# A dense matmul with an unused result after each piece of value products in sparse attention

**Profiler page.** One profiled execution on the slowest core, in us unless ns is written; L12 is line 12 of the kernel. 1 busy time (PEld: TensorE's weight loads), 2 busy tenths in 40 slices (PEclk: granted clock), 3 DMA queues, 4 the chain that ended last, 5 costly groups with the idle time before them and its releaser, 6 DMA issues.

```text
span 2421.0 us, 18703 instructions
## 1 busy us (share of the span) xinstructions
PE 1815.2 (75%) x5407; PEld 825.2 (34%) x5407; DVE 1527.2 (63%) x3381; ACT 557.0 (23%) x1702; POOL 720.7 (30%) x612
## 2 busy tenths in 40 slices
PE   6895589893978774867867777775778688687765
PEld 4343446432223222434323332332333233223221
DVE  0343441236989556668488598559559875648976
ACT  0101131001232211223133132214213232213222
POOL 4000000001344432333233345333234434434542
PEclk9997556796998996778978999897899899899988
DMA  9211120402989999999999999999799999999997
GB/s 287 66 51 24 36 50 1 174 0 112 421 350 394 421 419 356 363 388 389 414 397 375 413 421 385 411 394 379 281 398 418 397 389 419 409 421 421 406 390 302
DMA packets 146095, 759.20 MB, mean 314 GB/s; under 512 B 22204, under 2 KB 46664, under 8 KB 63944
## 3 DMA queue, kind: packets, MB, share of 16 engines
q0 software_dynamic: 84480, 608.21, 62.2%
q1 hardware_dynamic: 61512, 149.80, 16.7%
HBM read 752.35 MB, written 5.60 MB: 313 GB/s over the span
## 4 chain that ended last, share of the span: by engine, by line
DMA 23%; PE 20%; DVE 19%; issue 5%; SPq 2%; ACT 1%; POOL 1%; PEldq 1%; DVEq 1%; PEld 0%; ACTq 0%
DMA uv<-in_experts_dram,slots 15%; PE ps L1985 11%; DVE uv L1893 6%; PE ps L529 4%; DVE acc L1907 2%; DMA last_w<-in_odd_w_in_dram 2%; DMA first_w<-in_odd_w_in_dram 2%; DMA last_w<-in_peer_w_q_dram 1%; PE ps L878 1%; PE ps L850 1%; PE ps L689 1%; SPq L1597 1%; DVE route_s L1727 1%; PE ps L366 1%; DMA sample_rows<-in_peer_sub_keys_dram 1%
## 5 line engine op out<-in xcount | busy, mean ns | idle before, releaser
L1875 POOL DMA_INDIRECT uv<-in_experts_dram,slots x576 | 690.1, 1198 | 1640.3 <-PE ps L1985 948.1
L1985 PE MATMUL ps<-uv,diag 128*128 128x512 f32 (+1 forms) x1664 | 891.6, 677 | 260.4 <-ACT diag L1961 195.9
L1893 DVE CUSTOM_DVE_ANT_0 uv<-uv,x 128x1024 f32<-128x1024 f32 x512 | 621.9, 1225 | 363.3 <-DMA uv<-in_experts_dram,slots 284.0
L1985 PEld LDWEIGHTS ps<-uv,diag 128*128 128x128 f32 (+1 forms) x1664 | 314.3, 202 | 751.4 <-issue 450.9
L1939 ACT ACTIVATE gelu<-dot 128x2 f32<-128x2 f32 x288 | 58.6, 203 | 1060.3 <-DVE dot L1893 1060.0
L1907 DVE SCALAR_TENSOR_TENSOR acc<-uv,wgt,acc 128x1024 f32<-128x1024 f32 x155 | 198.8, 1282 | 1.4 <-ACT wgt L1948 1.3
L1948 ACT ACTIVATE wgt<-gate,gelu 128x1 f32<-128x1 f32 x576 | 138.1, 287 | 55.7 <-SPq L2088 23.5
L1961 ACT ACTIVATE diag<-const,wgt 128x128 f32<-128x128 f32 (+1 forms) x416 | 148.6, 386 | 9.4
L1893 DVE CUSTOM_DVE_ANT_0 uv<-uv,xs 128x1024 f32<-128x1024 f32 x64 | 78.0, 1225 | 51.3 <-DMA uv<-in_experts_dram,slots 45.6
L445 PE MATMUL ps<-even_w,xT 128*128 128x512 f32 (+3 forms) x240 | 101.1, 569 | 0.0
L529 PE MATMUL ps<-last_w,xT 128*128 128x512 f32 x160 | 77.9, 631 | 18.7 <-DMA last_w<-in_odd_w_in_dram 14.1
(11 more groups left out here) (435 smaller groups left out, 1909.0 us busy)
## 6 DMA issues: line engine op xcount, KB each, us to landing
sample_cache<-in_cache_dil_kv_dram SPq DMA_DIRECT2D x64, 256.0 KB, 9.5
sample_w_in<-in_odd_w_in_dram SPq DMA_DIRECT2D x12, 1024.0 KB, 10.7
first_w<-in_odd_w_in_dram SPq DMA_DIRECT2D x12, 1024.0 KB, 11.5
last_w<-in_odd_w_in_dram SPq DMA_DIRECT2D x12, 1024.0 KB, 13.5
uv<-in_experts_dram,slots POOLq DMA_INDIRECT x576, 10.9
even_w<-in_even_w_in_dram SPq DMA_DIRECT2D x8, 1024.0 KB, 5.8
uv<-in_peer_w_q_dram SPq DMA_DIRECT2D x8, 1024.0 KB, 13.5
late_w<-in_peer_w_q_dram SPq DMA_DIRECT2D x8, 1024.0 KB, 9.3
```

The costliest lines, as they stand in the source:

```text
L1875: self.k.nc.gpsimd.indirect_dma_start(out=self.uv[:, s % RING, :], out_offset=None, in_=self.table, in_offset=bass.IndirectOffsetOnAxis(ap ...
L1893: ins = nc.vector.tensor_tensor_reduce(self.uv[:, s % RING, 0:D], self.uv[:, s % RING, 0:D], x, 1.0, 0.0, ALU.mult, ALU.add, self.dot[:, g ...
L1985: last = nc.tensor.matmul(k.bank(c)[0:m, :], self.diag[:, s % RING, 0:m], self.uv[:, s % RING, D + 512 * c:D + 512 * (c + 1)], start=(j == ...
```

**Timings so far.**

| | us |
|---|---|
| median of 3 executions | 2425.44 (2414.98 to 2430.22) |
| profiled execution | 2422.81 |
| its span | 2421.0 |
| TensorE matmul busy | 1815.2 (75%) |
| VectorE busy | 1527.2 (63%) |
| ScalarE busy | 557.0 (23%) |
| GpSimd busy | 720.7 (30%) |
| mean granted TensorE clock | 0.855 of full speed |

**Reference program.**

```python
def nsa_core(q_nope, q_rope, qpos, kc, vc, ks_blk, vs_blk):
    s = jnp.einsum('bqhgd,bchd->bqhgc', q_nope, kc) * scale
    _, l, e = masked_softmax(s, avail[None, :, None, None, :])
    p_cmp = e / jnp.maximum(l, TINY)
    o_cmp = jnp.einsum('bqhgc,bchd->bqhgd', p_cmp, vc)
    ...
    ss = jnp.einsum('bqhgd,bhqkd->bhqgk', q_rope, kg) * scale
    _, l2, e2 = masked_softmax(ss, (kpos <= qpos[None, None, :, None])[:, :, :, None, :])
    o_slc = jnp.einsum('bhqgk,bhqkd->bqhgd', e2 / jnp.maximum(l2, TINY), vg)
    return o_cmp, o_slc
...
nsa = gates[:, :, 0] * o_cmp + gates[:, :, 1] * o_slc + gates[:, :, 2] * o_win
cat = jnp.concatenate([o.reshape(B, T, -1), nsa.reshape(B, T, -1)], axis=-1)
return cat @ w_out
```

**Change tried.**

`attention` gets an optional argument `filler`. Where it is given, every call of `values` ends with one more fp32 matmul of 128 rows by 128 columns by 512 moving columns, of the identity with the first 512 columns of the constants, into a PSUM bank that nobody reads from then. The matmul sits behind the semaphore increment that reports the value products, and itself waits for nothing and reports to nobody. Sparse attention passes bank 7 while the first prompt tile and the samples add up in bank 6, and bank 6 while the second tile adds up in bank 7. The other users of `attention` pass none.

```diff
-def attention(k, name, items, bufs, pairs=(0, 2), turn_banks=(4, 5), before_scores=(), before_values=()):
+def attention(k, name, items, bufs, pairs=(0, 2), turn_banks=(4, 5), before_scores=(), before_values=(), filler=None):
...
             if b == len(mms):
                 last.then_inc(summed, 1)
+            if filler:
+                nc.tensor.matmul(k.bank(filler(i)), k.c("ident"), k.const[:, 0:512], start=True, stop=True, skip_group_check=True)
...
-        alone(k, attention(k, "nsa", items, bufs), load_w_out)
+        alone(k, attention(k, "nsa", items, bufs, filler=lambda i: 6 if 6 <= i < 12 else 7), load_w_out)
```

**Forecast.** TensorE was taken to bound the stage's 129 us; all high gives 32 - 45 = -13 us (perhaps -20), all low +59, weighted 0.8 x (-15) + 0.2 x 59 = 0 us: 2426 us, between 2405 and 2458.

**Effect.** The edit cost 1.6% of the run time.

| | before | after |
|---|---|---|
| median | 2425.47 us (2414.98 to 2430.22, 4 executions) | 2463.42 us (2455.05 to 2471.69, 4 executions) |
| ratio, 95% interval | | 1.0165 [1.0132, 1.0198]: slower by over 1%, by less than 2% |
| profiled execution | 2422.81 us | 2468.94 us |
| its span | 2421.0 us | 2467.2 us |
| TensorE matmul busy | 1815.2 us | 1851.9 us |

The account below looks back on a forecast made before the run.

Parts of the forecast that it names:

- TensorE bounds the stage and the fillers are not hidden: Sparse attention, first to last value product: TensorE bounds these 129 us, none of the thirty added matmuls is hidden for long.
- the price of one filler: Each added 512-column matmul in sparse attention: 1.97 us at the low clock, 1.07 us at the high one.
- 80% of the way to high: Sparse attention's clock, mostly high in prompt items, mixed in samples: 0.8 x (-15) + 0.2 x 59 = 0 us.
- case for a slower end: Samples stay at 1.2 GHz, their 14 fillers cost 28 us, prompt about even: 2453 us; slower by over 1% given 0.32.
- the prompt's clock: Prompt items of sparse attention: dense work was expected to bring the high clock, 2.4 GHz, through most of them.

**Why the prediction was wrong.**

The measured outcome, 38 us slower, has one main cause: in the samples' part of sparse attention TensorE has next to no idle time behind a piece of value products, and a single filler does not raise its clock there, so each adds its whole length at 1.2 GHz. With the fillers in the samples alone the kernel took 2452.0 us against 2423.2 us before, 28.8 us more: 14 fillers at 2.03 us each in the samples' part. With the fillers in the prompt alone it took 2436.8 us, 13.6 us more. The two add up to 42 us; with both together the median was 38 us above the one before, and 40 us above the one that those two runs are compared with.

- **Right in the samples, not everywhere: TensorE bounds the stage and the fillers are not hidden.** The stage went from 129.4 to 165.9 us, 36.5 us more, and TensorE's wait for the load behind the stage stayed at 7.8 us (8.1 before), so the loss reached the end. In the second prompt tile two fillers stand in front of a wait for ScalarE of 1.96 us, and these two are hidden.
- **Right: the price of one filler.** Estimated 1.97 us at 1.2 GHz and 1.07 us at 2.4 GHz from value products of as many columns; measured 2.08 and 1.12 us.
- **Wrong: the step to "80% of the way to high".** The prediction let most of the prompt run at 2.4 GHz and the samples at a mixture of the two clocks, and took 80% of the way from a stage all at 1.2 GHz to one all at 2.4 GHz. In that sum the fillers cost 0.8 x 32 + 0.2 x 59 = 37 us and the other work gets shorter by about as much, which makes 0 us. Measured: the samples stayed at 1.2 GHz (20 us stretches with TensorE busy for 19.87 us had a grant of 0.50), and the mean grant of the whole stage was 0.64 (0.57 before), which is the high clock for some 28% of its time. The fillers kept TensorE busy for 52.7 us, and its other work in the stage got shorter by 16.7 us, from 119.1 to 102.4 us; that is 36 us more. The prediction's case for a slower end, that the samples stay at 1.2 GHz, had the mechanism (28 us for the samples, 2453 us), but it was given as the less likely one, and the range ended at 2458 us, below the 2463.4 us measured.
- **Partly right: the prompt's clock.** It did rise, from 0.58 to 0.79 of full speed. Yet the prompt part, which the prediction's case for a slower end put at about even, became 5.6 us longer. The fillers there took 20.4 us, and what they sped up got shorter by 15.7 us. The first four run at 1.2 GHz, before the clock rises, and a fifth (at 366 us) in a short drop of it. TensorE's idle time grew by another 1.0 us, 0.8 us of it in two places: in two of the second tile's items with two pieces the second value product comes 5.35 us behind the end of a later item's scores, before the change as after it, because its probabilities wait on ScalarE behind the exponentials of those scores. A faster TensorE only waits longer there (1.96 us, 1.55 before).
- **Missed: two prompt fillers fall behind the samples' first scores**, where the clock is dropping. In the run with prompt fillers alone that part of the stage was 3.9 us longer.

That the columns and the clock at which they run decide, and not the number of instructions alone, was shown from two sides. All 30 fillers cut to 8 columns cost 13.7 us in the stage (0.46 us each), not 36.5. Two fillers in place of one behind each piece of the samples took the grant to 1.00 from the end of the first pair on, and the kernel took 2439.8 us, 12.2 us less than with half the fillers; the stage was 19.6 us shorter. The samples' other work took 42.9 us of TensorE's time there in place of 61.5 us, 18.6 us less, and the 28 fillers took 29.6 us, so even then they do not pay. Whether fewer pairs would hold the clock, and so pay, was not tried.

The Trainium skill, page "TensorE: Matmul & The Clock Gate", section "Part 1: The HAM clock gate", says that the throttled state is the default and that "activity releases the throttle". The runs agree in part: with one filler behind each piece the samples' stretch was active for 19.87 of 20 us and stayed at a grant of 0.50, and with two it was active for 19.76 of 20 us and had 0.98.

Some microseconds are left unexplained: the medians are 0 to 7 us further from before than the stage alone grew. In the profiles the stage's first value product starts at 306.4 to 310.4 us, and from TensorE's first work behind the stage to the end it takes 1977 to 1985 us. No experiment was made on that.

**What to carry to other kernels.**

By the sums of this case, work added only to lift TensorE's clock can pay where the engine would otherwise idle, or where the work that it speeds up is longer, at one clock, than the fillers themselves; no run here shows a gain. In a stage that TensorE already fills, even the version that does lift the clock lost time here (+10.7 us in the samples). Price such a filler at both clocks before anything else, and don't take a busy share near 100% for a sign that the clock is or will be high: read the granted clock of the stretch. And where the clock rises, look for the places where another engine sets the time: there the higher clock gives nothing back.

**What was not expected of the hardware.**

- TensorE at 19.74 to 19.87 us busy in 20 us kept a granted clock of 0.50 for 60 us on end. The work was scores with 64 rows, turning, value products of 16 and 128 columns, and one 512-column matmul of 128 by 128 behind each piece (2.08 us each).
- Two such matmuls in place of one took the clock to 2.4 GHz at the end of the first pair (3.78 us for the first pair, 1.99 us for the second), and it held through scores with 64 rows, which had run at 0.50 in the same place before.
- A matmul of 8 columns behind a new 128 by 128 weight load lengthened the stage by 0.46 us (mean of 30, most of them at 1.2 GHz), nearly a quarter of what one of 512 columns did in the samples (2.0 us).
